# Expert weights by whole matrix: one 4 MB transfer and one wait instead of four of 1 MB

### What is the reference?

```python
def reference(x, ...):
    h = x
    for l in range(2):
        y = hybrid_mixer(h, w_in[l], ..., w_out[l])            # 16 heads of 64: 12 dilated, 4 forgetting
        h = layer_norm(ALPHA * h + y, ln1_g[l], ln1_b[l])
        y = grouped_moe(h, w_router, b_router, w_gate[l], w_up[l], w_down[l])
        h = layer_norm(ALPHA * h + y, ln2_g[l], ln2_b[l])
    return h

# grouped_moe: 4 groups x 4 experts; each token takes the best group and 2 experts in it
def expert_block(xblk, e):
    a = silu(xblk @ w_gate[e]) * (xblk @ w_up[e])              # each matrix 1024 x 1024 float32, 4 MB
    return a @ w_down[e]
```

### What was edited?

The host lays each expert matrix out so that a partition's 32 KB lie together. One transfer then fills four slots, after a wait for each of the four to be free, and raises only the first slot's semaphore; TensorE waits once for a matrix. The release of the slots by TensorE stays as it was, one by one. Weights of attention keep their transfers of 1 MB; slots that are not first in a group are filled by them alone now, so their semaphores are counted by the layer (`full_of`).

```diff
+AT_ONCE = 4
...
-           "w_gate": slots_of(a["w_gate"], 2), "w_up": slots_of(a["w_up"], 2), "w_down": slots_of(a["w_down"], 2),
+           **{n: slots_of(a[n], 2 * AT_ONCE) for n in ("w_gate", "w_up", "w_down")},
...
-                for i in range(4):
-                    s = first + i
-                    sp.wait_ge(ring_free[s], turn)
+                for i in range(4 // AT_ONCE):
+                    s = first + i * AT_ONCE
+                    for free in ring_free[s:s + AT_ONCE]:
+                        sp.wait_ge(free, turn)
                     src = expert_v[m][:, bass.ds(layer, 1), bass.ds(expert, 1), i, :]
-                    sp.dma_start(ring[:, s, :], src.rearrange("p l e f -> p (l e f)")).then_inc(ring_full[s], 16)
+                    sp.dma_start(ring[:, s:s + AT_ONCE, :].rearrange("p s n -> p (s n)"),
+                                 src.rearrange("p l e f -> p (l e f)")).then_inc(ring_full[s], 16)
...
+            def full_of(s, fulls):
+
+                return fulls[2] if s % AT_ONCE else fulls[UP <= s < ODD]
...
                 for i in range(4):
-                    pe.wait_ge(ring_full[first + i], gate_full)
-                    pe.wait_ge(ring_full[UP + i], full)
+                    if i % AT_ONCE == 0:
+                        pe.wait_ge(ring_full[first + i], gate_full)
+                        pe.wait_ge(ring_full[UP + i], full)
...
                 for s in range(4):
-                    pe.wait_ge(ring_full[DOWN + s], full)
+                    if s % AT_ONCE == 0:
+                        pe.wait_ge(ring_full[DOWN + s], full)
```

More of the change, by code:

```diff
@@ L422, in values @@
                     if t == 0 and k % 4 == 0:
-                        pe.wait_ge(ring_full[s], fulls[s >= UP])
+                        pe.wait_ge(ring_full[s], full_of(s, fulls))
                     mm = nc.tensor.matmul(acc[:, 3 if u else 1, :], actT[:, k, t * P:(t + 1) * P],
@@ L513, in sum_squares, with mix @@
                 mm.then_inc(ssq_done, 1)
-            def mix(l, t, ks, banks, first, last, gate_full):
+            def mix(l, t, ks, banks, first, last, fulls):
                 for k in ks:
                     if t == 0 and k % 2 == 0:
-                        pe.wait_ge(ring_full[ODD + k // 2], gate_full)
+                        pe.wait_ge(ring_full[ODD + k // 2], full_of(ODD + k // 2, fulls))
                     pe.wait_ge(o_copied, PAIRS * l + k + 1)
@@ L630, in narrow_item @@
                 for i in range(4):
-                    if i >= 1:
+                    if i >= 1 and i % AT_ONCE == 0:
                         pe.wait_ge(ring_full[UP + i], full)
@@ L758, in _ @@
                 gate_full = pe.snap(l * (16 * GATE_TURNS) + 16)
-                fulls = (gate_full, pe.snap(l * (16 * TURNS) + 16))
+                fulls = (gate_full, pe.snap(l * (16 * TURNS) + 16), pe.snap(l * 16 + 16))
                 first_half, second_half = range(4), range(4, KB)
@@ L795, in _ @@
                         pe.wait_ge(v_copied, UNITS * (l + 1))
-                        mix(l, 0, (0, 1), x_banks[0], 0, 5, gate_full)
+                        mix(l, 0, (0, 1), x_banks[0], 0, 5, fulls)
                     if p == 7:
-                        mix(l, 0, (2, 3), x_banks[0], 0, 5, gate_full)
+                        mix(l, 0, (2, 3), x_banks[0], 0, 5, fulls)
                 scores(l, 7)
                 turn_probs(l, 6)
-                mix(l, 0, (4, 5), x_banks[0], 0, 5, gate_full).then_inc(dil_done, 1)
+                mix(l, 0, (4, 5), x_banks[0], 0, 5, fulls).then_inc(dil_done, 1)
                 weigh_values(l, 6)
@@ L805, in _ @@
                 sum_squares(0)
-                mix(l, 1, (0, 1), x_banks[1], 0, 5, gate_full)
+                mix(l, 1, (0, 1), x_banks[1], 0, 5, fulls)
                 turn_probs(l, 7)
-                mix(l, 1, (2, 3), x_banks[1], 0, 5, gate_full)
+                mix(l, 1, (2, 3), x_banks[1], 0, 5, fulls)
                 weigh_values(l, 7)
-                mix(l, 1, (4, 5), x_banks[1], 0, 5, gate_full).then_inc(dil_done, 1)
+                mix(l, 1, (4, 5), x_banks[1], 0, 5, fulls).then_inc(dil_done, 1)
                 pe.wait_ge(sq_added, 6 * l + 6)
@@ L814, in _ @@
                     pe.wait_ge(dil_taken, TB * l + t + 1)
-                    mix(l, t, (6, 7), y_banks[t], 6, 7, gate_full).then_inc(proj_done, 1)
+                    mix(l, t, (6, 7), y_banks[t], 6, 7, fulls).then_inc(proj_done, 1)
                 for t in range(TB):
```

### What does the profiler show before the change?

One profiled execution on the slowest core, in us unless ns is written; L12 is line 12 of the kernel. 1 busy time (PEld: TensorE's weight loads), 2 busy tenths in 40 slices (PEclk: granted clock), 3 DMA queues, 4 the chain that ended last, 5 costly groups with the idle time before them and its releaser, 6 DMA issues.

```text
span 1377.7 us, 17387 instructions
## 1 busy us (share of the span) xinstructions
PE 1135.8 (82%) x6068; PEld 575.0 (42%) x6069; DVE 312.4 (23%) x791; ACT 182.2 (13%) x373; POOL 4.6 (0%) x12
## 2 busy tenths in 40 slices
PE   7999777799986677677999985999999876677675
PEld 5776443344333233233676653444453332223232
DVE  0544441011111111113154443001112111111113
ACT  2233210010010000010223310000001000000100
POOL 0000000000000000000000000000000000000000
PEclk9999879999999899989899977999999998889988
DMA  9914429999999999999931340665978999999995
GB/s 366 387 62 153 146 92 421 377 424 422 422 422 422 422 422 421 422 422 420 389 122 64 151 153 32 246 241 216 408 302 358 422 422 422 422 422 422 422 422 213
DMA packets 62361, 444.85 MB, mean 323 GB/s; under 512 B 7152, under 2 KB 7408, under 8 KB 8944
## 3 DMA queue, kind: packets, MB, share of 16 engines
q1 hardware_dynamic: 61168, 440.10, 78.5%
q0 software_dynamic: 1152, 4.19, 0.9%
HBM read 443.22 MB, written 1.05 MB: 322 GB/s over the span
## 4 chain that ended last, share of the span: by engine, by line
PE 56%; DMA 31%; issue 6%; DVE 3%; SPq 2%; ACT 0%; DVEq 0%; ACTq 0%
DMA ring<-in_w_up_dram 23%; PE lo L659 9%; PE lo L547 9%; PE lo L559 9%; PE acc L446 8%; DMA ring<-in_w_down_dram 8%; PE acc L424 4%; PE lo L534 4%; PE acc L522 3%; SPq L341 2%; PE acc L613 1%; PE lo L823 1%; PE acc L498 1%; PE lo L486 1%; PE acc L716 1%
## 5 line engine op out<-in xcount | busy, mean ns | idle before, releaser
L559 PE MATMUL lo<-ring,work 128*32 128x512 f32 x2112 | 281.6, 670 | 148.2 <-DMA ring<-in_w_up_dram 107.0
L559 PEld LDWEIGHTS lo<-ring,work 128*32 128x32 f32 x2112 | 65.6, 120 | 342.2 <-issue 158.1
L547 PE MATMUL lo<-ring,work 128*64 128x512 f32 x672 | 152.8, 609 | 24.5 <-issue 22.5
L534 PEld LDWEIGHTS lo<-work,h 128*128 128x128 f32 x1088 | 134.3, 198 | 56.3 <-issue 52.1
L534 PE MATMUL lo<-work,h 128*128 128x128 f32 x1088 | 150.5, 289 | 2.5 <-DVE work L1253 2.5
L659 PE MATMUL lo<-ring,work 128*128 128x512 f32 x288 | 129.6, 611 | 15.8 <-issue 15.8
L446 PE MATMUL acc<-actT,ring 128*128 128x256 f32 x512 | 119.2, 388 | 0.0
L446 PEld LDWEIGHTS acc<-actT,ring 128*128 128x128 f32 x512 | 98.4, 195 | 14.9 <-issue 1.6
L547 PEld LDWEIGHTS lo<-ring,work 128*64 128x64 f32 x672 | 48.2, 140 | 123.8 <-issue 113.6
L659 PEld LDWEIGHTS lo<-ring,work 128*128 128x128 f32 x288 | 55.9, 196 | 86.6 <-issue 86.6
L995 ACT ACTIVATE work<-lo 64x512 f32<-64x512 f32 x22 | 13.1, 594 | 495.1 <-PE lo L559 495.1
(11 more groups left out here) (183 smaller groups left out, 694.5 us busy)
## 6 DMA issues: line engine op xcount, KB each, us to landing
ring<-in_w_gate_dram SPq DMA_DIRECT2D x128, 1024.0 KB, 15.7
ring<-in_w_up_dram SPq DMA_DIRECT2D x128, 1024.0 KB, 19.0
ring<-in_w_down_dram SPq DMA_DIRECT2D x128, 1024.0 KB, 25.0
ring<-in_w_in_dram SPq DMA_DIRECT2D x24, 1024.0 KB, 24.8
ring<-in_w_out_dram SPq DMA_DIRECT2D x8, 1024.0 KB, 28.8
ln_gb<-in_ln_dram POOLq DMA_DIRECT2D x8, 512.0 KB, 7.3
cst<-in_consts_dram SPq DMA_DIRECT2D x1, 1544.0 KB, 18.2
h<-in_x_dram SPq DMA_DIRECT2D x1, 1024.0 KB, 5.5
```

What stands on the lines that cost most here:

```text
L534: mm = nc.tensor.matmul(lo[:, 2 + k // 4, (k % 4) * P:(k % 4 + 1) * P], h[:, t, k * P:(k + 1) * P], place_t[:, t], start=(k % 4 == 0 and t ...
L547: mm = nc.tensor.matmul(lo[half * W:(half + 1) * W, bank, :], lhsT, ring[:, s, at:at + 512], start=start, stop=stop, skip_group_check=True)
L559: return nc.tensor.matmul(lo[at * T:(at + 1) * T, bank, :], lhsT, ring[:, s, col:col + 512], start=start, stop=stop, skip_group_check=True)
```

### What were the times without the change?

| | |
|---|---|
| median of 3 runs | 1375.39 us (1371.46 to 1375.77) |
| the profiled execution | 1379.4 us, span 1377.7 us |
| PE busy | 1135.8 us (82%) |
| DVE, ACT busy | 312.4 us (23%), 182.2 us (13%) |
| moved by DMA | 444.85 MB, mean 323 GB/s over the span |
| chain that ended last | PE 56%, DMA 31%, issue 6% |
| products of tiny items, L559 | 2112 instructions, 281.6 us, idle 148.2 us before them, 107.0 of it until ring<-in_w_up_dram |

### What was predicted before the run?

Where the change acts, DMA transfers at 422 GB/s were taken to bound the kernel. A loss of 27 us in tiny items plus 16 us at layer starts and ends made 43 us; forecast 1416 us, between 1392 and 1438.

### What happened to the run time?

The kernel now needs 2.4% more time.

The changed kernel takes 1411.38 us (median of 6 runs, 1404.98 to 1414.16) against 1375.58 us of the kernel before (6 runs): a ratio of 1.0245, 95% interval 1.0215 to 1.0276, or 36 us slower. The profiled executions span 1408.2 us and 1377.7 us.

A forecast was written before the change was run, and what follows sets the result against it.

The forecast's parts named there:

- the sum: Whole kernel: 27 us from 17 tiny items at net 1.6 us each, plus 16 us from two layers, 43 us slower.
- the two stretches in which transfers bound the kernel: About 375 to 645 us and 1047 to 1360 us: DMA engines full, claimed as a little over half of the span.
- The engines run dry for about 9.5 + 0.3 + 2.1 - 9.9 = 2 us per item.: Items of at most 32 rows: products, reissue and transfer start outlast the queued down, leaving DMA empty about 2 us each.
- I take 0.4 us: Per item: three in four of the 16 short packets per transfer go, an estimated 0.4 us gained, leaving net 1.6 us.
- Items with more rows "should not lose": Items with more than 32 rows free the gate matrix at their first up product, so no loss.
- Layers start later by 6 to 7 us: Start of each layer's weight stream: later by about 9.5 - 2 = 6 to 7 us.
- Layers end later by about 5 us: Each layer's last item: gate, up and all of down run after landing, where one quarter of down was left; about 5 us.
- Two layers: some 20 us, of which I keep 16.: Later starts and ends of both layers together: some 20 us, of which 16 us entered the total.
- The way to the other side, about 1360 us: Fewer, four times longer packets raise 422 GB/s by 3% or more, queue never dry: about 1360 us; faster had 6%.

### Why was the prediction right, and which of its terms were mis-sized?

The forecast was 1416 us (1392 to 1438), slower; measured were 1411.38 us, 36 us slower where the sum said 43. (1375.4 and 43 make 1418, so the figure stated is 2 us under its own sum. And the two stretches in which transfers bound the kernel, 270 and 313 us, are 42% of the span and not a little over half; the sum counts items and doesn't use this.)

The main cause is the one forecast, in the items of at most 32 rows (tiny items): the stream of weights runs dry once per tiny item, because TensorE begins a matrix pair only when all of up is there and SyncE reissues only when all of gate is free. Neither half does it alone. With TensorE waiting for whole matrices but slots reissued one by one, the kernel took 1385.5 us; with whole-matrix reissue alone, 1382.3 us; with both, on unchanged 1 MB transfers, 1431.8 us, against 1376.7 us of the kernel before beside them. And with gate's release moved ahead of up's landing, all else as in the changed kernel, the time from one landing of up to the next (the period of a tiny item) fell from 30.75 to 29.14 us, and the kernel took 1399.2 us.

- *"The engines run dry for about 9.5 + 0.3 + 2.1 - 9.9 = 2 us per item."* The mechanism held, and the size nearly. The terms are the products behind the landing of up, reissue, start and completion of a transfer, less the transfer of down. The burst of products was 8.5 to 9.6 us long, reissue took 0.4, start and completion 2.3, down 9.7. The gap is 30.75 - 29.14 = 1.6 us in the item that starts at 1294.33; over the 15 tiny items that are followed by another gate matrix the period is 31.0 us on average, and the gap 1.9. The period follows the burst: landings after bursts of 9.03, 8.70 and 8.51 us came 31.40, 31.09 and 30.78 us later, always 22.3 to 22.4 us more than the burst. The Trainium skill's page "DMA: Bandwidth & Descriptors" (Anatomy of one DMA) puts about 2.0 us on a DMA beside its bytes, mostly completion, for transfers issued by GpSimd. The transfers here are issued by SyncE, and their traces come close: 2.1 us above the transfer time at 1 MB, 2.3 us at 4 MB. The 422 GB/s before show that a filled queue hides it.
- *"I take 0.4 us" for fewer and longer packets.* Mis-sized: full engines moved 432 GB/s with 32 KB packets and 422 with 8 KB ones, so 12.58 MB take 29.1 and not 29.8 us, 0.7 us less per item. Against the 29.8 us of before, a tiny item lost 0.8 to 2.1 us (periods of 30.6 to 31.9), 1.2 on average and not 1.6. In sum: over the landings of the first layer from 384.03 to 653.11 us 10.6 us more than eight periods of 29.82 and a last one of 19.9 (no gate follows), over the second's from 1079.38 to 1377.24 us 9.6 us more than nine and the last. That is 20 us where the sum had 27.
- *Items with more rows "should not lose".* Held: from the landing at which a narrow item's up products start to the next took 29.14 us (540.01 to 569.15) and 29.15 us (1110.02 to 1139.17), the new full rate.
- *Layers start later by 6 to 7 us.* Held in the first: the first transfer is issued 10.3 us after the first product where it was 3.8. From its first product to the first product of the tiny item behind the narrow ones that layer took 7.0 us longer (195.65 to 384.03 us against 193.54 to 374.97). (The working, "9.5 - 2 = 6 to 7", should have said 7.5.) The second layer begins with wide items that TensorE bounds; the loss comes behind them, at the first tiny item of the filled stream: from its start to the next landing of up's last part took 29.3 us (1050.08 to 1079.38), where it took 25.6 (1035.66 to 1061.27), so 3.7 us. The stretch of the wide items ahead of it was 6 us shorter in the changed kernel's profile (870.13 to 1050.08 us against 849.63 to 1035.66). In the profiles of the four kernels of the experiments it spreads between 180 and 189 us, so no cause is claimed.
- *Layers end later by about 5 us.* Mis-sized: from the last up's landing to the last scatter 15.7 us (1377.24 to 1392.93) against 13.0 before (that landing taken as 9.9 us ahead of down's last, at 1359.4), so 2.7 us. The last item's burst took 7.08 us, not 9.5, and its down had not to be waited for.
- *"Two layers: some 20 us, of which I keep 16."* By its own terms (6 to 7 and 5 us for each layer) it is about 23, and no reason is given for the 16. Measured are 7.0 + 3.7 + 2 x 2.7 = 16 us, so that this figure came out is luck. With the 20 us of the tiny items they make 36, and less the 6 of the wide items' stretch 30, where the two profiles differ by 30.5; the medians differ by 36.
- *The way to the other side, about 1360 us, needed 3% more rate and a queue that never runs dry.* The rate did rise, by 2.4%, and it saved the change from worse: the same waits with 1 MB transfers took 20 us more. But the queue did run dry.

### What carries over to other kernels?

In a ring that streams at the full DMA rate, ask what is still queued when a block lands, and compare it with the round trip of computing on the block, freeing it, reissuing and starting the transfer. Coarser waits on one side of the ring are nearly free while the other side stays fine; on both sides the consumer's time enters the loop of the stream. If a large transfer is wanted for its rate, release its buffer from work that needs not wait for the newest block. Here that took the changed kernel from 1411.4 to 1399.2 us and no further: gate and up one after the other cost TensorE 12.25 us where together they cost 7.07, and the kernel before, with its 1 MB transfers and fine waits, stayed the fastest.

### What did the runs show that was not expected?

- The longer transfers gave 2.4% of rate on full engines (432 against 422 GB/s, 9.7 against 9.9 us for 4 MB). Per engine and matrix there are 8 long and 1 short packet where there were 32 and 4, so 0.23 us for 27 packets, some 8.5 ns each if all count alike. The Trainium skill's page "DMA: Bandwidth & Descriptors" (Bandwidth, Measured) has about 10.5 ns per packet in a 4 KB transfer issued by GpSimd; by that figure the 27 packets would be an estimated 0.28 us, and the 0.23 us here come close. Whether the short or the long packets carry it no run here separates.
- The two waits don't add: 0.5% and 0.4% alone, 3.8% together.
- The DMA-bound stretch of a kernel can depend on TensorE's clock. The burst of products at the landing was 8.5 to 9.9 us long behind a wait of 4 to 12 us, and 7.07 behind one of 2.5 us or less. In the changed kernel, burst by burst (us, PE busy, PEld busy, DVE, ACT, POOL, granted clock, DMA share, GB/s):

```profile
1294.33:1302.79 8.46, 8.46 (x65) 2.19 (x65) 0.00 (x0) 0.00 (x0) 0.00 (x0) 0.83 1.00 434
...
1377.24:1384.31 7.07, 7.07 (x65) 2.05 (x65) 0.16 (x1) 0.00 (x0) 0.00 (x0) 1.00 1.03 445
```

Length times granted clock is 7.0 us in the first and 7.1 in the second. At 1.00 the clock is at its upper level, 2.4 GHz, all the time; 0.83 is the mean of a burst that began at the lower one, 1.2 GHz. With both waits every microsecond of the burst lengthened the period; with TensorE's wait alone none did.
